# A row of 1/rms carried to all partitions by a store and a broadcast load, and new orders of the gates, slot 0 and the own stage

## The chip, the cores and the metric

One Trainium2 chip, 8 cores, one program on all of them. The metric is the device time of the slowest core in microseconds. The cores don't exchange data: each owns 256 of the 2048 prompt tokens and 16 sample tokens, and recomputes the recurrence over all tokens before its own.

## The reference

One layer of a streaming encoder: a token mixer with two parallel groups behind one input projection, then a gated feed-forward net, each with a residual, and a final norm.

```
def rms_norm(x, g):
    return x * rsqrt(mean(x * x, -1) + EPS) * g
...
    p = rms_norm(x, norm1) @ w_in            # 1024 -> 3080: u_a, v_a, q, k, v, z, beta, a
    y_a = rms_norm(gelu(u_a) * (W_s_masked @ gelu(v_a) + b_s))
    q, k, v = silu(causal_conv(qkv, width 4)); q, k = l2norm(q), l2norm(k)
    beta = sigmoid(b);  g = -exp(a_log) * softplus(a + dt_bias)
    # gated delta rule, 4 heads of 128, in chunks of 64 tokens:
    M = beta * (k k^T) * decays (strictly lower);  u, w = solve(M + I, [v*beta, k*beta*exp(cumsum g)])
    delta = u - w S;  o = q_dec S + attn delta;  S = exp(g_last) S + k_dec^T delta
    y_b = rms_norm(o) * silu(z)
    x = x + concat(y_a, y_b) @ w_o
    x = x + (silu(h2 @ w_gate) * (h2 @ w_up)) @ w_down      # h2 = rms_norm(x), 1024 -> 2816 -> 1024
    y = rms_norm(x, final_norm)
```

What the change is about is the first norm. The factor 1/rms of a token scales every column of its projection, so the kernel projects the raw tokens and multiplies by the factor when it empties the bank. Tokens lie along the free dimension there, and the factor is needed as a row of 256 values that is the same on all 128 partitions.

## The kernel before, in words

**Tiles and stages.** Tokens come in macro tiles of 256. In stage 0 a core loads the key and value weights, splits them into two fp32r parts (`kv_high` on ScalarE, `kv_low` on VectorE, L1624) and projects macro tile 0 to keys and values: 8 blocks of 128 channels, each in two halves of 12 matmuls (`project`, L1989 to L1991, three products for the two parts). Then slots s = 0 to 8 follow. In slot s the unit s (tile s; 7 is the core's own tile, 8 the samples) goes through its keys (`silu`, `turn_keys`, `keys_keys`), its gates, and the inverses of its triangular chunks. These begin with 16x16 blocks, which POOL solves by 15 substitutions of two operations each (L1097, L1101), after the blocks went through a scratch tensor in memory (SP `diagonals`, L959 and L965; back with `inverse_out`, L982 and L987); TensorE then doubles the blocks to 32, 64 and 128 (`level16_...` to `level64_...`) in the next slot, where the unit's delta rule (`solve_state`, `solve`, `update`, `state`) runs as well. In the gaps of this chain TensorE runs the 16 half blocks of the next tile's projection, in the last slots those of q, v_a, u and z. Two banks take projections in turn, and a half-finished pair is held up when VectorE has not emptied the bank of the item before the last (`cin`, L1584).

**The factor.** For tile 0 it is made by TensorE. For tile m ≥ 1, ScalarE squares a copy of the tokens that lies with tokens along the partitions (`x_sums`, L1189: two passes with sums, then Ln and Exp) and has `r_tok`, 128x2. At the start of the slot that projects tile m, `x_scale(m)` turns it: TensorE multiplies `r_tok`, broadcast along the columns, by the identity into the bank `r_rows` (L2018), and ScalarE copies the last four columns of the old row (the halo, L1217) and the 256 new ones (L1221) to the one buffer `r_x`. `ba_project` (L1587) and every emptying of a projection bank (L1584) read it; of a key or value block VectorE then does the last tap (`keep`, L1610) and three more (L1635).

**The order** is written out by hand. `steps()` yields one list of steps, and each engine runs those for which it has a handler, in that order; SP is such an engine and issues all loads and stores. `f()` puts the next half block of the projections, `sub(n)` the next n substitutions, `late_taps` and `late_muls` the emptying work that VectorE still owes. Waits are on semaphores and made by the handlers themselves.

In slot 0 the list has: scale, loads of the next tile, decays, silu, turn_keys, keys_keys, the gates of unit 1 (`gates`), products, the gate sums (`sums`, for which POOL spreads the gates, L1080), diagonals, four parts of splitting the next tile (POOL L1064) with a half block each, all 15 substitutions, keys_decayed, inverse_out, turn_values, x_sums(2). In a steady slot the gates of the next unit stand between `solve_state` and `solve`, their sums behind `solve`.

**The end of the recurrence.** In the own slot (7) and the last slot (8) the sample unit and the own outputs are done beside q, v_a, u and z. The gMLP result and the recurrent one make y, which is split in two parts (`y_split`: the high part on ScalarE, the low part of the gMLP half on POOL, L1127, the rest on VectorE), and `mix_half` projects it with w_o. After it come the feed-forward net and the last norm, which use the front of `r_x` for their own factors.

Of the kernel before, what the change touches and what calls it, by code (L numbers as in the profile page):

```python
# [18 lines left out]
P = 128  # L19
# [76 lines left out]
def steps():  # L96
# [100 lines left out]
    for i, b in enumerate(macro_blocks()):  # L197
# [3 lines left out]
        if i + 3 < KC:  # L201
            add("kv_high", i + 3)
        if i == 2:
            add("gates", 0)
# [3 lines left out]
        if i + 2 < KC:  # L208
            kv_low(i + 2)
# [13 lines left out]
    for s in range(SAMPLE + 1):  # L223
# [46 lines left out]
        if last_slot:  # L270
# [19 lines left out]
            sub(3)  # L290
            f()
            add("level64_lx", OWN_U)
            sub(3)
# [72 lines left out]
        if s == 0:  # L366
# [239 lines left out]
def build(nc, d):  # L606

    with nc.cleanup_on_exit(), ExitStack() as ctx:
# [105 lines left out]
        fold_half = sb("fold_half", [P, 2, 2 * H_B])  # L714
# [9 lines left out]
        r_x = sb("r_x", [P, OW])  # L724
        sum_tok, r_tok = sb("sum_tok", [P, PAIR + 1]), sb("r_tok", [P, PAIR + 1])
# [16 lines left out]
        square_sum = junk[:].rearrange("p a b -> p (a b)")  # L742
        state_p, state_s = sb("state_p", [P, H_B, P]), sb("state_s", [P, H_B, P])
# [74 lines left out]
        names = """consts_loaded consts_ready neg_a_exp masks_ready masks_r x_loaded sq_ready parts_pe ln_x rstd_ready rows_pe r_halo r_ready xt_loaded  # L818
# [10 lines left out]
            y_ready y_hi_ready y_lo_ready gmlp_lo_ready w_hi_ready w_lo_ready res_loaded mix_done x1_ready x1n_ready  # L829
# [62 lines left out]
        def _(sp):  # L892
# [31 lines left out]

            def kv_load(i):
# [91 lines left out]
            run(dict(setup=setup, gates_load=gates_load, scratch_zero=scratch_zero, x_load=x_load, xt_load=xt_load,  # L1017
# [5 lines left out]
        def _(pool):  # L1023
            def setup():
# [30 lines left out]
                step(pool.memset(r_x[:], 1.0))  # L1055
# [67 lines left out]
            def y_split(part):  # L1123
                if part == 0:
                    pool.wait_ge(s["y_hi_ready"], 1)
                    for c in range(G_A):
                        pool.tensor_tensor(y_lo[:, c], y[:, c], y_hi[:, c].bitcast(F32), ALU.subtract)\  # L1127
                            .then_inc(s["gmlp_lo_ready"], 1)

# [9 lines left out]
            def down(k, half):  # L1139
# [6 lines left out]
                else:  # L1146
# [3 lines left out]
                     sums=gates_spread, substitute=substitute, decay_mask=decay_mask, w_split=w_split, y_split=y_split, mix_split=mix_split,  # L1150
# [3 lines left out]
        def _(act_):  # L1154
# [34 lines left out]
            def x_sums(m):  # L1189
# [9 lines left out]
                act_.wait_ge(s["rows_pe"], m)  # L1199
# [5 lines left out]
            def x_scale(m):  # L1205

                act_.wait_ge(s["rows_pe"], m + 1)
                if m == 0:
                    act_.wait_ge(s["masks_ready"], 1)
                    act_.activation(r_x[:, 0:NW], r_rows[:, 0:NW], ACT.Ln, bias=eps[:], scale=1.0 / (Q32 * D_MODEL))\  # L1210
                        .then_inc(s["r_halo"], 1)
                    act_.wait_ge(s["r_halo"], 2)
                    act_.activation(r_x[:, 0:NW], r_x[:, 0:NW], ACT.Exp, scale=-0.5).then_inc(s["r_ready"], 1)
# [3 lines left out]
                act_.activation(r_x[:, 0:HALO], r_x[:, UT:NW], ACT.Copy).then_inc(s["r_halo"], 1)  # L1217
                act_.wait_ge(s["r_halo"], m + 2)
                if m == OWN_U:
                    act_.activation(r_x[:, OW - ST:], r_rows[:, UT:UT + ST], ACT.Copy)  # L1220
                act_.activation(r_x[:, HALO:NW], r_rows[:, 0:UT], ACT.Copy).then_inc(s["r_ready"], 1)  # L1221
# [37 lines left out]
            def keep(m, b):  # L1259

                if m < OWN_U:
                    return
# [225 lines left out]
            def rsqrt_of(bank, count):  # L1488
                act_.wait_ge(s["ss1_pe"], count)
                act_.activation(r_x[:, 0:TOK], bank[:, 0:TOK], ACT.Ln, bias=eps[:], scale=1.0 / D_MODEL)\  # L1490
                    .then_inc(s["ln_1"], 1)
                act_.wait_ge(s["ln_1"], count)
                act_.activation(r_x[:, 0:TOK], r_x[:, 0:TOK], ACT.Exp, scale=-0.5).then_inc(s["r1_ready"], 1)
# [38 lines left out]
        def _(dve):  # L1532
# [7 lines left out]
            def copied_masks():  # L1540
# [4 lines left out]
                dve.tensor_tensor(fold_half[:], quarters[:, 0:2, 0:2 * H_B], quarters[:, 2:4, 0:2 * H_B], ALU.add)\  # L1545
# [33 lines left out]
            def scaled_to(to, item, m, columns):  # L1579
# [4 lines left out]
                return dve.tensor_tensor(to, pr[item % 2][:, 0:columns.stop - columns.start], r_x[:, columns], ALU.mult)\  # L1584
# [14 lines left out]
            def keep(m, b):  # L1599
                c = conv_no(m, b)  # L1600
                scaled_conv(number["project", (m, b)], c, m)
                if m == OWN_U:
                    return
# [299 lines left out]
            def y_split(part):  # L1903
                if part == 0:
                    return
# [36 lines left out]
            def hidden_silu(c):  # L1942
                dve.wait_ge(s["gate_pe"], c + 1)
                dve.wait_ge(s["r1_ready"], 1)
                dve.tensor_tensor(t_gate[c % 2], ps[2 + 2 * (c % 2)][:, 0:TOK], r_x[:, 0:TOK], ALU.mult)\
# [535 lines left out]
```

## Time and profile before

| what | value |
|---|---|
| median of 3 runs | 745.1 us (737.08, 745.1, 746.79) |
| the profiled execution | 746.79 us |
| its span, slowest core (core 2) | 745.1 us |
| spans of the eight cores | 730.7 to 745.1 us |
| mean granted TensorE clock | 0.958 (core 2) to 0.973 (core 6) |
| TensorE, VectorE, ScalarE, POOL busy on core 2 | 670.0, 490.6, 390.0, 223.7 us |
| the chain that ended last | PE 64%, DVE 18%, issue 6%, ACT 6%, POOL 4%, DMA 1% |

An execution's time is a little longer than the span, which runs from the first to the last instruction of the slowest core. PE is TensorE, DVE VectorE, ACT ScalarE, POOL GpSimd, SP SyncE, whose work is only the issue of DMAs. In the timeline a row gives the start, the duration of the merged instructions, the engine, the line, output and inputs, the shape and the count; a bracket gives the idle time of the engine ahead of it and what ended this. Lines are those of the kernel before. A slot takes some 40 to 50 us; slot 0 begins near 50 us, slot 1 near 90, slot 3 near 190, the last slot near 430.

### The profile page before, as it was taken

What the parts mean: (1) busy time and instruction counts of PE and PEld (TensorE: products, weight loads), DVE (VectorE), ACT (ScalarE), POOL (GpSimd) and SP (SyncE); (2) the same over time, 40 slices, a digit from 0 to 9 for tenths busy, and PEclk for the clock granted to TensorE, in tenths of its full rate; (3) what the DMA queues carried; (4) which work ended last, traced back from release to release, by engine and by line L of the source; (5) the groups of instructions that cost most, each with busy time, mean ns of one, the idle gap of its engine ahead of it and who ended that gap; (6) DMA issues with size and microseconds to landing.
All of it is one profiled execution on the core that took longest, in us unless ns stands there. A gap on an engine that the chain in (4) does not pass through costs nothing.

```text
span 745.1 us, 16946 instructions; the slowest of 8 cores (730.7 to 745.1 us)
## 1 busy us (share of the span) xinstructions
PE 670.0 (90%) x6726; PEld 638.2 (86%) x6726; DVE 490.6 (66%) x1043; ACT 390.0 (52%) x886; POOL 223.7 (30%) x409
## 2 busy tenths in 40 slices
PE   3787869989999899999989888997999999999995
PEld 2777769979889898899988778877999999999995
DVE  5886827849688496685767647468966666665441
ACT  5726582473754737536376473355554444445431
POOL 3203722525155251360466763144400000000000
PEclk9999978999999899899999999899999999999998
DMA  8512060120302103001033232116655555566431
GB/s 250 163 47 78 6 166 12 36 92 12 126 12 56 73 13 133 11 12 59 11 97 98 85 97 86 31 32 191 181 170 172 183 168 179 172 207 202 160 117 60
DMA packets 55479, 75.58 MB, mean 101 GB/s; under 512 B 38216, under 2 KB 40392, under 8 KB 53608
## 3 DMA queue, kind: packets, MB, share of 16 engines
q1 hardware_dynamic: 55400, 74.50, 33.3%
q8 instruction: 53, 0.87, 0.5%
q14 instruction: 26, 0.21, 0.1%
HBM read 71.07 MB, written 3.42 MB: 100 GB/s over the span
## 4 chain that ended last, share of the span: by engine, by line
PE 64%; DVE 18%; issue 6%; ACT 6%; POOL 4%; DMA 1%; DVEq 0%; SPq 0%; ACTq 0%; POOLq 0%
PE bank L1989 16%; PE bank L1991 15%; PE bank L1990 15%; DVE work L1635 3%; PE bank L2124 3%; PE bank L2201 2%; PE bank L2243 2%; PE bank L2111 2%; POOL block_inv_sb L1101 2%; POOL block_tmp_sb L1097 1%; PE bank L2090 1%; DVE work L1789 1%; PE bank L2179 1%; DVE kv L1624 1%; DVE kv L1923 1%
## 5 line engine op out<-in xcount | busy, mean ns | idle before, releaser
L1989 PE MATMUL bank<-x,kv 128*128 128x260 f32 (+3 forms) x1048 | 316.8, 302 | 27.3 <-DVE kv L1624 11.7
L1991 PE MATMUL bank<-x,kv 128*128 128x260 f32 (+3 forms) x1048 | 305.1, 291 | 0.0
L1990 PE MATMUL bank<-x,kv 128*128 128x260 f32 (+3 forms) x1048 | 304.9, 291 | 0.0
L1989 PEld LDWEIGHTS bank<-x,kv 128*128 128x128 f32 x1048 | 202.5, 193 | 34.1 <-DVE kv L1624 11.7
L1990 PEld LDWEIGHTS bank<-x,kv 128*128 128x128 f32 x1048 | 202.9, 194 | 0.6 <-issue 0.2
L1991 PEld LDWEIGHTS bank<-x,kv 128*128 128x128 f32 x1048 | 202.6, 193 | 0.0
L1635 DVE SCALAR_TENSOR_TENSOR work<-cin_sb,cols_sb,work 128x256 f32<-128x256 f32 (+1 forms) x204 | 121.4, 595 | 11.1 <-ACT cin_sb L1253 5.3
L1923 DVE TENSOR_TENSOR kv<-kv 128x1024 fp32r<-128x1024 f32 (+1 forms) x68 | 89.5, 1326 | 58.6 <-ACT kv L1479 58.5
L1479 ACT ACTIVATE kv<-kv 128x1024 fp32r<-128x1024 f32 (+1 forms) x80 | 89.4, 1117 | 15.3 <-PE bank L1991 12.8
L1097 POOL TENSOR_TENSOR block_tmp_sb<-block_in_sb,block_inv_sb 64x15 f32<-64x15 f32 (+7 forms) x120 | 37.7, 314 | 85.4 <-DMA block_in_sb<-blocks 76.6
L1120 POOL TENSOR_TENSOR kv<-kv 128x256 fp32r<-128x256 f32 x56 | 42.2, 784 | 63.4 <-ACT kv L1479 61.2
L1064 POOL TENSOR_TENSOR x<-x 128x520 fp32r<-128x520 f32 (+1 forms) x24 | 31.4, 1310 | 92.0 <-ACT x L1233 92.0
L1080 POOL TENSOR_TENSOR work<-upto_sb,g_parts_sb 128x512 fp32r<-128x512 f32 x32 | 35.5, 1109 | 51.8 <-DVE g_parts_sb L1680 49.7
L1989 PE MATMUL bank<-work,kv 128*128 128x272 f32 x176 | 50.7, 288 | 0.0
L1991 PE MATMUL bank<-work,kv 128*128 128x272 f32 x176 | 50.6, 288 | 0.0
L1990 PE MATMUL bank<-work,kv 128*128 128x272 f32 x176 | 50.5, 287 | 0.0
L1101 POOL TENSOR_TENSOR block_inv_sb<-block_inv_sb,block_tmp_sb 64x15 f32<-64x15 f32 (+7 forms) x120 | 40.6, 338 | 9.4
L1145 POOL COPY cin_sb<-x 128x272 f32<-128x272 f32 x1 | 0.4, 410 | 142.1 <-ACT x L1513 142.1
L1337 ACT ACTIVATE work<-bank,gates_sb 128x128 f32<-128x128 f32 x64 | 17.4, 384 | 39.3 <-PE bank L2243 39.3
L1505 ACT ACTIVATE work<-x 128x272 fp32r<-128x272 f32 x22 | 9.5, 431 | 47.4 <-DVE x L1954 47.4
L1989 PEld LDWEIGHTS bank<-work,kv 128*128 128x128 f32 x176 | 33.1, 188 | 0.0
L1990 PEld LDWEIGHTS bank<-work,kv 128*128 128x128 f32 x176 | 33.1, 188 | 0.0
(262 smaller groups left out, 1079.2 us busy)
## 6 DMA issues: line engine op xcount, KB each, us to landing
kv<-w_items SPq DMA_DIRECT2D x66, 512.0 KB, 4.2
kv<-w_down SPq DMA_DIRECT2D x16, 704.0 KB, 4.3
x<-x_tokens SPq DMA_DIRECT2D x7, 1024.0 KB, 8.9
x<-x_prefix SPq DMA_DIRECT2D x6, 1040.0 KB, 7.1
work<-w_kv SPq DMA_DIRECT2D x8, 512.0 KB, 7.7
x<-x_own SPq DMA_DIRECT2D x1, 1120.0 KB, 5.5
out_y<-x SPq DMA_DIRECT2D x4, 272.0 KB, 2.2
x<-x_prefix SPq DMA_DIRECT2D x4, 260.0 KB, 6.8
```

The costliest lines, as they stand in the source:

```text
L1064: pool.tensor_tensor(per_chunk(x_lo[m % 2], n)[:, own], per_chunk(xin, n)[:, own], per_chunk(x_hi[m % 2], n)[:, own].bitcast(F32), ALU.sub ...
L1080: pool.tensor_tensor(to[0:rows, i, own], each(upto[0:rows, 0:rows], e // 2), wide(g_parts[0:rows, i, own].bitcast(F32), rows), ALU.mult)\
L1097: pool.tensor_tensor(part, block_in[own, 0:l, l:l + 1].to_broadcast([n, l, r]), block_inv[own, l:l + 1, l:].to_broadcast([n, l, r]), ALU.m ...
L1101: pool.tensor_tensor(above, above, part, ALU.subtract).then_inc(s["block_step"], 1)
L1120: last = pool.tensor_tensor(lo[:, own], raw_of(i)[:, own], hi[:, own].bitcast(F32), ALU.subtract)
L1479: act_.activation(split_of(i)[0], raw_of(i), ACT.Copy).then_inc(s["w_hi_ready"], 1)
L1635: dve.scalar_tensor_tensor(out=to[:, 0:n], in0=cin[:, c % 2, 1 + t:1 + t + n], scalar=cols[:, at:at + 1], in1=to[:, 0:n], op0=ALU.mult, op ...
L1923: dve.tensor_tensor(lo, raw_of(i), hi.bitcast(F32), ALU.subtract).then_inc(s["w_lo_ready"], 1)
L1989: pe.matmul(out, w_h, x_h, start=start, stop=False)
L1990: pe.matmul(out, w_h, x_l, start=False, stop=False)
L1991: return pe.matmul(out, w_l, x_h, start=False, stop=stop)
L2124: last = pe.matmul(heads(gb[i], rows, rows)[:, h], k, k, start=True, stop=True)
```

## The change

The row goes another way: SP stores `r_tok` (two values of each partition, 256 in all) to a scratch tensor in memory and loads this row, broadcast to all partitions, into one of two buffers `r_x[m % 2]`. The step `x_sums(m)`, until now ScalarE's alone, thereby has an SP part, at the same place of the list. TensorE's `x_scale` and ScalarE's 256-column copy go; ScalarE still copies the four halo columns from the other buffer and now waits for the transfer first. `level32_xlx` needs no wait for the row any more. In stage 0 the last tap of tile 0 goes from VectorE to ScalarE. y's first low part goes from POOL's four operations to one of VectorE. The rest is order: in stage 0, slot 0, the steady slots, the own slot and the last one.

```diff
 # stage 0 (in the loop over blocks)
             add("kv_high", i + 3)
+        if i + 2 < KC:
+            kv_low(i + 2)
         if i == 2:
             add("gates", 0)
...
         kv_block(0, b, 1)
-        if i + 2 < KC:
-            kv_low(i + 2)
 # last slot
-            sub(3)
             f()
             add("level64_lx", OWN_U)
-            sub(3)
+            sub(6)
...
-            add("state", OWN_U, 1)
             add("out_sums", OWN_U, 0)
             f()
             add("y_split", 0)
+            add("state", OWN_U, 1)
...
             add("residual_load")
-            f()
             add("out_norm", OWN_U, 0)
             add("out_norm", SAMPLE, 0)
             add("out_norm", OWN_U, 1)
+            f()
 # slot 0
             add("keys_keys", 0)
-            add("gates", 1)
-            late_taps()
-            f()
             add("products", 0)
-            add("sums", 1)
+            add("keys_decayed", 0)
             f()
             add("diagonals", 0)
             add("inverse_start", 0)
+            add("gates", 1)
+            f()
+            add("turn_values", 0)
+            add("sums", 1)
+            f()
             add("negated", 1)
             subs += substitution(0)
+            sub(15)
             for part in range(X_PARTS):
                 weigh(prepared, part)
                 split_part()
                 f()
-            sub(15)
-            add("keys_decayed", 0)
-            f()
             add("inverse_out", 0)
-            add("turn_values", 0)
             f()
             add("x_sums", prepared)
 # steady slots and own slot
         late_taps(1)
-        add("gates", nxt)
         held_taps()
         chain("solve", 0)
+        add("gates", nxt)
         f()
-        sub(15)
-        add("sums", nxt)
+        if not own_slot:
+            sub(15)
         chain("update", 0)
         chain("state", 0)
+        add("sums", nxt)
         add("negated", nxt)
+        if own_slot:
+            sub(15)
 # buffers
-        r_x = sb("r_x", [P, OW])
+        r_x = [sb("r_x0", [P, TOK]), sb("r_x1", [P, OW])]
 # SP
+            def x_sums(m):
+                r_rows_d, done, more = d["r_rows"], 32 * (m - 1), 16 if m == OWN_U else 0
+                sp.wait_ge(s["rstd_ready"], m)
+                sp.dma_start(r_rows_d[m, 0:UT].rearrange("(i p) -> p i", p=P), r_tok[:, 0:PAIR],
+                             allow_slow_non_contiguous=True).then_inc(s["r_moved"], 16)
...
+                sp.wait_ge(s["r_moved"], done + 16 + more)
+                if m > 1:
+                    sp.wait_ge(s["pr_free"], number["project", (m - 2, blocks[-1])] + 1)
+                    sp.wait_ge(s["r_ready"], m)
+                sp.dma_start(r_x[m % 2][:, HALO:NW], r_rows_d[m:m + 1, 0:UT].to_broadcast([P, UT])).then_inc(s["r_moved"], 16)
...
 # ScalarE, x_sums
-                act_.wait_ge(s["rows_pe"], m)
+                past(act_, s["r_moved"], 32 * (m - 2) + 16 if m > 1 else 0)
 # ScalarE, x_scale
-                act_.wait_ge(s["pr_free"], number["project", (m - 1, blocks[-1])] + 1)
+                act_.wait_ge(s["r_moved"], 32 * m + (32 if m == OWN_U else 0))
                 act_.wait_ge(s["r_ready"], m)
...
-                act_.activation(r_x[:, HALO:NW], r_rows[:, 0:UT], ACT.Copy).then_inc(s["r_ready"], 1)
+                act_.activation(r_x[m % 2][:, 0:HALO], r_x[(m - 1) % 2][:, UT:NW], ACT.Copy).then_inc(s["r_ready"], 1)
 # ScalarE and VectorE, keep
-                if m < OWN_U:
+                if 0 < m < OWN_U:
                     return
...
-                if m == OWN_U:
+                if m in (0, OWN_U):
                     return
 # POOL, y_split (its four operations); VectorE, y_split
-                if part == 0:
-                    return
 # TensorE
-            def x_scale(m):
...
             def level32_xlx(u):
                 pe.wait_ge(s["lx32_ready"], u + 1)
-                pe.wait_ge(s["r_ready"], min(u + 2, OWN_U) + 1)
...
-                pe.wait_ge(*((s["y_lo_ready"], 2) if half else (s["gmlp_lo_ready"], G_A)))
+                pe.wait_ge(s["y_lo_ready"], 3 if half else 1)
```

## Rows read from the trace of the kernel before

**Rows 1.** The page's head and its section of busy times, core 2.

```profile
span 745.1 us, 16946 instructions; the slowest of 8 cores (730.7 to 745.1 us)
...
PE 670.0 (90%) x6726; PEld 638.2 (86%) x6726; DVE 490.6 (66%) x1043; ACT 390.0 (52%) x886; POOL 223.7 (30%) x409
```

**Rows 2.** Timeline of PE, early: start, us, form, xcount, [idle before <-releaser].

```profile
34.26 0.59 PE L1989 MATMUL bank<-x,kv 128*128 128x260 f32 x1 [3.42 <-DVE cin_sb L1584]
...
55.72 0.55 PE L2111 MATMUL bank<-ident_sb,work 128*128 128x128 f32 x3 [0.68 <-ACT work L1278]
...
68.93 0.39 PE L1989 MATMUL bank<-x,kv 128*128 128x260 f32 x1 [2.80 <-DVE cin_sb L1584]
...
78.74 1.54 PE L2111 MATMUL bank<-ident_sb,work 128*128 128x128 f32 x6 [2.97 <-ACT work L1337]
...
96.92 0.77 PE L2111 MATMUL bank<-ident_sb,work 128*128 128x128 f32 x5
...
106.07 0.26 PE L2158 MATMUL bank<-x_sb,work 32*32 32x32 f32 x2 [4.88 <-issue]
```

**Rows 3.** Timeline of PE, a steady slot, last slot, output projection.

```profile
219.03 0.71 PE L2243 MATMUL bank<-delta_sb,work 128*128 128x128 f32 x4 [1.07 <-DVE delta_sb L1798]
...
430.28 0.28 PE L2090 MATMUL bank<-x,after_r_sb 16*16 16x64 f32 x2 [4.54 <-POOL x L1080]
...
452.46 0.73 PE L2187 MATMUL bank<-work,x_lx_sb 64*64 64x64 f32 x9 [2.43 <-DVE x_lx_sb L1754]
...
505.55 0.36 PE L1989 MATMUL bank<-x,kv 128*128 128x272 f32 x1 [2.24 <-POOL x L1127]
```

**Rows 4.** Timeline of DVE in stage 0.

```profile
26.01 0.17 DVE L1658 TENSOR_TENSOR small_sb<-bank,cols_sb 128x8 f32<-128x8 f32 x1 [1.62 <-ACT small_sb L1286]
...
30.35 2.06 DVE L1624 TENSOR_TENSOR kv<-work,kv 128x1024 fp32r<-128x1024 f32 x1
...
46.81 0.48 DVE L1635 SCALAR_TENSOR_TENSOR work<-cin_sb,cols_sb,work 128x256 f32<-128x256 f32 x1
```

**Rows 5.** Timeline of ACT: r of tiles 1 and 5, row copy.

```profile
37.33 0.20 ACT L1203 ACTIVATE r_tok_sb<-r_tok_sb 128x2 f32<-128x2 f32 x1
...
51.28 0.39 ACT L1221 ACTIVATE r_x_sb<-bank 128x256 f32<-128x256 f32 x1
...
220.62 0.20 ACT L1203 ACTIVATE r_tok_sb<-r_tok_sb 128x2 f32<-128x2 f32 x1
```

**Rows 6.** Timeline of SP's DMA issues: inverse_out, slots 0 and 3.

```profile
90.59 0.83 SPq L982 DMA_DIRECT2D inverses<-block_inv_sb  x2
...
230.29 1.89 SPq L982 DMA_DIRECT2D inverses<-block_inv_sb  x2
```

**Rows 7.** DMA issues: transfer, queue, count, KB each, median us to landing.

```profile
xt_sb<-inverses SPq DMA_DIRECT2D x8, 128.0 KB, 2.8
...
inverses<-block_inv_sb SPq DMA_DIRECT2D x16, 32.0 KB, 1.9
...
work<-x_sample SPq DMA_DIRECT2D x1, 64.0 KB, 8.5
```

**Rows 8.** Timeline of POOL: first and last of slot 0's 30 substitution operations.

```profile
77.93 0.40 POOL L1097 TENSOR_TENSOR block_tmp_sb<-block_in_sb,block_inv_sb 64x15 f32<-64x15 f32 x1
...
90.35 0.21 POOL L1101 TENSOR_TENSOR block_inv_sb<-block_inv_sb,block_tmp_sb 64x15 f32<-64x15 f32 x1
```

**Rows 9.** Windows (us; PE, PEld, DVE, ACT, POOL; PEclk; DMA; GB/s), and queues' section.

```profile
103.00:105.00 2.00, 0.00 (x0) 0.00 (x0) 0.00 (x0) 0.30 (x1) 0.00 (x0) 0.50 1.00 320
...
q8 instruction: 53, 0.87, 0.5%
```

**Rows 10.** Timeline of PE: a row product and what follows it.

```profile
190.88 0.61 PE L2018 MATMUL bank<-ident_sb,r_tok_sb 128*128 128x128 f32 x4
...
191.42 0.87 PE L2034 MATMUL bank<-x,ba_w_sb 128*32 128x260 f32 x12
```

**Rows 11.** Timeline of POOL: the samples' gate parts.

```profile
429.08 1.15 POOL L1080 TENSOR_TENSOR x<-upto_sb,g_parts_sb 16x32 fp32r<-16x32 f32 x4
```

More of the change, by code:

```diff
@@ L723, in build @@
         tails = sb("tails", [P, 12, 2 * (CONV_W - 1)])
-        r_x = sb("r_x", [P, OW])
-        sum_tok, r_tok = sb("sum_tok", [P, PAIR + 1]), sb("r_tok", [P, PAIR + 1])
+        r_x = [sb("r_x0", [P, TOK]), sb("r_x1", [P, OW])]
+        r_norm = r_x[0]
+        sums_and_roots = sb("sums_and_roots", [P, 2, PAIR + 1])
+        sum_tok, r_tok = sums_and_roots[:, 0], sums_and_roots[:, 1]
         cin = sb("cin", [P, 2, OW])
@@ L923, in xt_load @@
                     sp.dma_start(x_tok_s, d["x_sample"]).then_inc(s["xt_loaded"], 16)
+            def x_sums(m):
[3 more added lines that the diff above has]
+                             allow_slow_non_contiguous=True).then_inc(s["r_moved"], 16)
+                if m == OWN_U:
+                    sp.dma_start(r_rows_d[m, UT:UT + ST].rearrange("(p i) -> p i", i=1), r_tok[0:ST, PAIR:PAIR + 1],
+                                 allow_slow_non_contiguous=True)\
+                      .then_inc(s["r_moved"], 16)
+                sp.wait_ge(s["r_moved"], done + 16 + more)
[3 more added lines that the diff above has]
+                sp.dma_start(r_x[m % 2][:, HALO:NW], r_rows_d[m:m + 1, 0:UT].to_broadcast([P, UT])).then_inc(s["r_moved"], 16)
+                if m == OWN_U:
+                    sp.dma_start(r_x[m % 2][:, OW - ST:], r_rows_d[m:m + 1, UT:UT + ST].to_broadcast([P, ST]))\
+                      .then_inc(s["r_moved"], 16)
             def kv_load(i):
@@ L1015, in finish @@
                 sp.wait_ge(s["v_stored"], 16)
-            run(dict(setup=setup, gates_load=gates_load, scratch_zero=scratch_zero, x_load=x_load, xt_load=xt_load,
+            run(dict(setup=setup, gates_load=gates_load, scratch_zero=scratch_zero, x_load=x_load, xt_load=xt_load, x_sums=x_sums,
                      kv_load=kv_load, w_load=w_load, diagonals=diagonals,
@@ L1054, in setup @@
                 step(pool.memset(x64[:], 0.0))
-                step(pool.memset(r_x[:], 1.0))
+                step(pool.memset(r_x[0][:], 1.0))
+                step(pool.memset(r_x[1][:], 1.0))
                 step(pool.memset(sum_tok[:], 0.0))
@@ L1121, in w_split @@
                     last.then_inc(s["w_lo_ready"], 1)
-            def y_split(part):
-                if part == 0:
[L1125 to L1128, printed above, removed]
             def mix_split(k):
@@ L1149, in _ @@
             run(dict(setup=setup, x_split=x_split,
-                     sums=gates_spread, substitute=substitute, decay_mask=decay_mask, w_split=w_split, y_split=y_split, mix_split=mix_split,
+                     sums=gates_spread, substitute=substitute, decay_mask=decay_mask, w_split=w_split, mix_split=mix_split,
                      down=down))
@@ L1489, in rsqrt_of @@
                 act_.wait_ge(s["ss1_pe"], count)
-                act_.activation(r_x[:, 0:TOK], bank[:, 0:TOK], ACT.Ln, bias=eps[:], scale=1.0 / D_MODEL)\
+                act_.activation(r_norm[:, 0:TOK], bank[:, 0:TOK], ACT.Ln, bias=eps[:], scale=1.0 / D_MODEL)\
                     .then_inc(s["ln_1"], 1)
                 act_.wait_ge(s["ln_1"], count)
-                act_.activation(r_x[:, 0:TOK], r_x[:, 0:TOK], ACT.Exp, scale=-0.5).then_inc(s["r1_ready"], 1)
+                act_.activation(r_norm[:, 0:TOK], r_norm[:, 0:TOK], ACT.Exp, scale=-0.5).then_inc(s["r1_ready"], 1)
             def ffn_norm():
@@ L1583, in scaled_to @@
                 emptied_in_order(dve, item)
-                return dve.tensor_tensor(to, pr[item % 2][:, 0:columns.stop - columns.start], r_x[:, columns], ALU.mult)\
+                return dve.tensor_tensor(to, pr[item % 2][:, 0:columns.stop - columns.start], r_x[m % 2][:, columns], ALU.mult)\
                           .then_inc(s["pr_free"], 1)
@@ L1968, in finish @@
                 for own in OUT_PARTS:
-                    dve.tensor_tensor(x1[:, own], x1[:, own], over_chunks(r_x[:, 0:TOK], own), ALU.mult)\
+                    dve.tensor_tensor(x1[:, own], x1[:, own], over_chunks(r_norm[:, 0:TOK], own), ALU.mult)\
                        .then_inc(s["out_ready"], 1)
@@ L2008, in square_fold @@
                 pe.matmul(r_rows[:, 0:NW], ones[:], square_sum[:, 0:NW], start=True, stop=True).then_inc(s["rows_pe"], 1)
-            def x_scale(m):
-                if m == 0:
-                    return
-                pe.wait_ge(s["masks_ready"], 1)
-                pe.wait_ge(s["rstd_ready"], m)
-                past(pe, s["r_ready"], m)
-                past(pe, s["delta_ready"], PAIR * (m - 2))
-                for i in range(PAIR):
-                    last = pe.matmul(r_rows[:, i * P:(i + 1) * P], r_tok[:, i:i + 1].to_broadcast([P, P]), ident[:],
-                                     start=True, stop=True)
-                if m == OWN_U:
-                    last = pe.matmul(r_rows[:, UT:UT + ST], r_tok[0:ST, PAIR:PAIR + 1].to_broadcast([ST, P]),
-                                     ident[0:ST, 0:ST], start=True, stop=True)
-                last.then_inc(s["rows_pe"], 1)
             def ba_project(m):
@@ L2373, in finish @@
                 pe.matmul(db[1][:, 0:TOK], ones[:], sq_2[(KC - 1) % 2], start=False, stop=True).then_inc(s["ss1_pe"], 1)
-            run(dict(square_sums=square_sums, square_fold=square_fold, x_scale=x_scale, ba_project=ba_project, project=project, own_project=own_project, gates=gates_, sums=sums,
+            run(dict(square_sums=square_sums, square_fold=square_fold, ba_project=ba_project, project=project, own_project=own_project, gates=gates_, sums=sums,
                      decays=decays, turn_keys=turn_keys, keys_keys=keys_keys, turn_values=turn_values,
@@ L2395 @@
     out_v=((ST, D_A), "ExternalOutput"),
+    r_rows=((OWN_U + 1, UT + ST), "Internal"),
     blocks=((E8, P, Q32), "Internal"), inverses=((E8, P, Q32), "Internal"),
```

23 lines of the change are left out of this document (9 added, 14 removed).

## The prediction

> **What bounds the kernel now.** I read the head of the page first: the slowest core spans 745.1 us and its TensorE is busy for 670.0 of them [rows 1], so 75.1 us are without a matmul. Everything that can be won lies in these, in matmuls that are no longer issued, and in stretches at the lower clock. I followed the chain that ended last, which is mostly TensorE itself, and then went through TensorE's instructions in order of time for those with an idle time before them; the releaser behind each is what a change must bring earlier. On the other seven cores the same places show.
>
> Three kinds stand out. In stage 0 and slot 0, TensorE waits for VectorE and ScalarE: 3.42 us at 34.26, 2.80 at 68.93 and 2.97 at 78.74 [rows 2]. In slot 1 it stops for 4.88 us at 106.07 with the releaser "issue": nothing in the program holds it. In the window before its end TensorE executes nothing, the DMA engines are fully busy (share 1.00, 320 GB/s), and the queue list has a queue of 53 instruction packets [rows 9]; I read it as instructions that come late behind the loads that SP issues at the slot's start. In the steady slots the waits are short, as the 1.07 us for `delta` at 219.03; larger ones come back at the end of the recurrence: 4.54 us at 430.28 on POOL's gate parts, 2.43 at 452.46 on VectorE, 2.24 at 505.55 on POOL's low part of y [rows 3].
>
> **The change part by part.** The sum is made against the profiled execution, 746.8 us (its span of 745.1 and 1.7 around it). That is 0.2% above the median of the three runs, 745.1, and I carry the difference over to the median.
>
> 1. *Stage 0.* `kv_low` (2.06 us on VectorE) moves ahead of the gates and taps, into a time in which VectorE idles for 1.62 us [rows 4]. It no longer delays the emptying that TensorE waits for at 34.26. VectorE is still the later engine, so I keep about 1.5 of the 3.42 us: −1.9 (0 to −3.4).
>
> 2. *The first row.* The last-tap product `keep` of stage 0 goes from VectorE to ScalarE, in ScalarE's list ahead of `x_sums(1)`. Before, ScalarE ran ahead of VectorE and had r at 37.5 [rows 5]. Now it must follow VectorE to block 5, whose taps start at 46.81 [rows 4]; r comes at about 47.9. The row then takes a store and a load. Nearest rows: a 32 KB store to scratch lands in 1.9 us and a load back in 2.8 [rows 7]; with 0.3 us between them, the estimate is 5 us. The row is there at 52.9. Before, the copy from the bank ended at 51.67 (51.28 + 0.39) [rows 5], and 4.05 us later (decays, table load, silu) TensorE began to turn the keys, at 55.72 [rows 2]. With 0.2 us for the four halo columns, the new keys come at 56.8 to 57.2: net +1.1 after the 1.9 us that I gained ahead of it have been eaten (−1.5 if the row hides, +2.5 if its two transfers take half as long again).
>
> 3. *Slot 0.* Products and decayed keys come earlier, the gates later. The waits of 2.80 and 2.97 us give way to one of about 2.7 us where TensorE needs the gates for the sums (they now follow the products, so VectorE has about the same list ahead of them); the blocks of slot 0 end about 3 us earlier. The substitutions now precede the splits on POOL, so `inverse_out(0)`, which stands after them on SP, goes out earlier as well: they took 77.93 to 90.56 = 12.6 us [rows 8], and SP's scratch store followed at 90.59 [rows 6]. With a start at about 73 they end near 86. But SP's row of `x_sums(2)` is queued behind that store: SP also waits there for the store to land, and the row's own store follows at about 88. With 5 us the row lands near 93, and ScalarE, VectorE and the projections' emptying at the start of slot 1 wait for it. The same four us from row to keys as in slot 0 put the turn of slot 1's keys at 97, where it was before, 96.92 [rows 2]. What slot 0 wins is thus given back by the row: cumulative 0 (−3 to +2), which takes in the terms of 1 and 2.
>
> 4. *Slot 1's stop.* The loads of slot 1 don't depend on the row and go out about 3 us earlier, while TensorE reaches the stopping place at the same time. The instructions come earlier by as much: 4.88 − 2.8 = 2.1 us are left, −2.8 (0 to −4.9; the 3 us less a little for the loads' own spread). By the Trainium skill, "Runtime: NRT & Kernel Launch", section "Instruction fetch mechanics", the crossing of an instruction block is mostly hidden; by that the stop would not be a fetch at all, would not shrink, and the sum would be −4.8 instead of −7.6. The trace speaks rather for the fetch, since the window has no other releaser and no free DMA time.
>
> 5. *The removed product.* Each of the slots 2 to 6 loses two row products of TensorE, 0.54 us (190.88 to 191.42) [rows 10]: 5 × 0.54 = −2.7. Slots 0 and 1 are counted above. ScalarE loses a 0.39 us copy per slot, off the path. In steady slots the row costs nothing: r is ready at 220.82 [rows 5], SP is free until `inverse_out` at 230.29 [rows 6], and 5 us of row fit into those 9.5. If that cover were gone, SP's `inverse_out`, and behind it the 16-blocks' solve of the next slot, would be late by the rest.
>
> 6. *The order of the gates in steady slots.* VectorE does the gates of the next slot after the solve, so `delta`, for which TensorE waits 1.07 us at 219.03 [rows 3], can come earlier; the state that follows ends on the same VectorE work. Taken as 0 (0 to −0.7 in each of 6 slots; no loss, as the same work stands in the list).
>
> 7. *Own slot.* POOL does the gate parts of the samples ahead of its last 15 substitutions, not behind them. The 4.54 us at 430.28 go, but the substitutions end 1.15 us later, the time of the parts' four operations [rows 11], and the level-16 product of the last slot, with a store, a load and a transposition behind the substitutions, now stops TensorE instead. Taken as 0 (+1.2 to −4.5).
>
> 8. *Last slot.* `level64_lx` before three substitutions, the own state behind y's low part: −1.1 of the 2.43 us at 452.46 (0 to −2.4). y's low part goes from four POOL operations to one on VectorE: −1.0 of the 2.24 us at 505.55 (0 to −2.2); VectorE's list is full there, so I take half.
>
> 9. *The rest.* Instruction packets of other slots shift against the load bursts: 0, with +5 for one new stop like slot 1's, and ±3 for the clock.
>
> Sum: 0 (1 to 3) − 2.8 − 2.7 + 0 + 0 − 1.1 − 1.0 = −7.6 us. 746.8 − 7.6 = 739.2 for a profiled execution, 745.1 − 7.6 = **737.5 us** on the median (−1.0%).
>
> **The rivals.**
> *A, the rows come in time.* If a small row is stored and loaded in about 3 us, or the lists have more slack than I see, the waits named above go for good: 1.9 (stage 0) + 3.1 (2.80 + 2.97 less a remaining 2.7) + 1.0 (keys no longer late) + 2.8 + 3.8 (seven products) + 4.5 + 2.4 + 2.2 = 21.7, so 723 us. For it: in five of seven slots the row has 9.5 us. Against it: the two critical rows, of slots 0 and 1, are issued only just before they are needed.
>
> *B, the row chain is long.* The mechanism is the pair of transfers on SP, a store of 256 single values of 4 bytes and a broadcast to 128 partitions behind it; ScalarE, VectorE and so the two projection banks wait for it at the start of slots 0 and 1. A chain of L us costs 2 × (L − 5) there; from L = 16 also the steady slots pay, as 9.5 us of cover and the rest of the slot end then. At 16 us the time is 745.1 − 7.6 + 22 = 759.5, the point from which it is slower by 2%; at 18 it would be 763 plus the steady slots' share, about 770. For it: inside a burst a 64 KB load took 8.5 us to land [rows 7]. Against it: both transfers of a chain of 17 us would have to be as slow as that, and at these places SP's scratch transfers land in 1.9 to 2.8 us. The Trainium skill speaks for it: "DMA: Bandwidth & Descriptors", section "Specifications", states that a DMA below 512 bytes does a read-modify-write; no row here shows what 4-byte writes cost.
>
> *C, nothing moves.* The late gates, POOL and the fetch stops take the place of the waits, one for one: 745 us. For it: five waits of the same size have different releasers, and the terms above already give most of slot 0 back.
>
> **How the numbers follow.** Forecast case 0.57 (own range 731 to 746: bounds of the terms taken with their signs mixed), A 0.20, C 0.15, B 0.08. The limits of ±2%, about what a measurement of this kernel tells from no change, lie at 730.2 and 760.0. Faster: A and some 0.08 of the forecast case whose terms 3, 4 and 7 all fall well, 0.28. Slower: B, 0.08. Within: 0.64. The range reaches from 721, where A with a little less is left out, to 752, C with one new stop of 5 us and a bad clock; about 0.07 below and 0.1 above are left out.
>
> **What would show it.** In the changed profile: no row products on TensorE; its stop in slot 1 at about 2 us; keys of slot 0 turned near 57 and those of slot 1 near 97; a wait of ScalarE at the start of slots 0 and 1 whose releaser is the row's transfer, and none in slots 2 to 6; the first wait of the last slot at the level-16 product instead of the samples' sums. Wrong would be: a row that lands in 3 us or in 8 (terms 2 and 3), a stop in slot 1 of unchanged length (4), or the waits of the last slots unchanged or gone altogether (7 and 8).

## The result: 10% slower

The changed kernel takes 819.9 us (median of 10 runs, 816.3 to 822.2), the kernel before 742.2 beside it: a ratio of **1.105, 95% interval 1.101 to 1.108**. Forecast were 737.5 us, and 721 to 752 as the range. Comparisons leave disturbed runs out, so a ratio can differ a little from that of two medians.

The page of after, its slowest core (core 0): span, busy times, the chain that ended last by engines and by lines.

```profile
span 816.1 us, 16885 instructions; the slowest of 8 cores (805.8 to 816.1 us)
...
PE 671.2 (82%) x6696; PEld 636.5 (78%) x6696; DVE 482.2 (59%) x1036; ACT 390.5 (48%) x886; POOL 222.2 (27%) x406
...
PE 48%; DMA 22%; DVE 12%; ACT 6%; issue 5%; POOL 5%; SPq 1%; DVEq 0%; ACTq 0%; POOLq 0%
PE bank L1999 12%; PE bank L2001 11%; PE bank L2000 11%; DMA inverses<-block_inv_sb 7%; DMA r_rows<-sums_and_roots_sb 6%; DMA r_x_sb<-r_rows 4%; DMA xt_sb<-inverses 3%; PE bank L2119 2%; DVE work L1647 2%; POOL block_inv_sb L1124 2%; POOL block_tmp_sb L1120 2%; PE bank L2106 2%; ACT x L1209 1%; PE bank L2173 1%; DVE kv L1933 1%
```

TensorE is as busy as before (671.2 against 670.0 us [rows 1]), but 145 us of the span are without a matmul, not 75. The chain now lies on DMA for 22%, where it lay for 1%, and by line it names three transfers: the row's store (6%), the row's load (4%), and the inverses' scratch store (7%), which the change did not touch.

The row's transfers on two neighbouring cores, in SP's timeline and ScalarE's (start, duration, instruction). First core 0: store, load and first use in slot 0; then, at the end of slot 1, store and load of the row for slot 2 (tile 3), the inverses' store and the load behind it.

```profile
46.64 0.38 SPq L932 DMA_DIRECT2D r_rows<-sums_and_roots_sb  x1
53.47 0.33 SPq L942 DMA_DIRECT2D r_x_sb<-r_rows  x1
...
69.26 0.20 ACT L1233 ACTIVATE r_x_sb<-r_x_sb 128x4 f32<-128x4 f32 x1 [19.81 <-DMA r_x_sb<-r_rows]
...
157.51 0.38 SPq L932 DMA_DIRECT2D r_rows<-sums_and_roots_sb  x1
165.06 0.34 SPq L942 DMA_DIRECT2D r_x_sb<-r_rows  x1
165.50 0.91 SPq L1004 DMA_DIRECT2D inverses<-block_inv_sb  x2
179.85 0.38 SPq L1009 DMA_DIRECT2D xt_sb<-inverses  x1
```

Then core 1 in slot 0.

```profile
47.45 0.38 SPq L932 DMA_DIRECT2D r_rows<-sums_and_roots_sb  x1
63.22 0.33 SPq L942 DMA_DIRECT2D r_x_sb<-r_rows  x1
...
69.53 0.21 ACT L1233 ACTIVATE r_x_sb<-r_x_sb 128x4 f32<-128x4 f32 x1 [19.26 <-DMA r_x_sb<-r_rows]
```

SP issues the load once the store has landed, so the distance from store to load is the store: 6.8 us on core 0, 15.8 on core 1. The load then takes 15.8 us on core 0 and 6.3 on core 1. Both chains come to 22 us and end at the same moment. The pairs 2 and 3, 4 and 5, 6 and 7 show the same in slot 0: one core 7 to 10 and 11 to 15, the other 15 to 16 and 6 to 7. It looks as if the second store waits for the first, and the first core's load for the second store. Over all slots and cores the same split shows: of the 28 loads that run while the neighbour's store is under way, 25 take 11.3 to 16.9 us until ScalarE's first use, and the other 28 take 4.7 to 7.4. At the end of slot 1 the inverses' store, issued 0.4 us behind the row's load, lands only about when the load does: 14.3 us later, where 1.9 was usual [rows 7].

Where TensorE pays, core 0: the turn of slot 0's keys, and the level-16 product at the start of slots 1 and 4; then the two groups of waits that add up all of them (total, times, longest).

```profile
72.86 1.97 PE L2106 MATMUL bank<-ident_sb,work 128*128 128x128 f32 x8 [20.76 <-ACT work L1290]
...
130.59 1.05 PE L2134 MATMUL bank<-x_sb,lt_sb 32*32 32x16 f32 x64 [20.97 <-DVE x_sb L1750]
...
296.74 1.05 PE L2134 MATMUL bank<-x_sb,lt_sb 32*32 32x16 f32 x64 [9.73 <-DVE x_sb L1750]
...
PE bank L2134 <- DVE x_sb L1750: 66.7, 8, 21.0
...
PE bank L2106 <- ACT work L1290: 20.8, 1, 20.8
```

66.7 + 20.8 = 87.5 us, where the same two groups had 3.3 us before. That is somewhat more than the 78 us that the kernel lost: the orders gave a part back. The wait costs the clock too. The windows of the first two stops (us; busy PE, PEld, DVE, ACT, POOL; granted clock; DMA share; GB/s):

```profile
53.00:73.00 20.00, 0.14 (x1) 0.14 (x2) 2.49 (x6) 3.71 (x6) 0.00 (x0) 0.59 0.62 92
...
113.00:131.00 18.00, 0.41 (x31) 0.42 (x35) 2.15 (x5) 3.00 (x5) 0.00 (x0) 0.55 0.73 93
```

With TensorE idle the granted clock goes to its lower level (0.50, which is 1.2 GHz; the windows' means are 0.59 and 0.55), and it is still 0.50 in the first 4 us after each stop (73 to 77, 131 to 135), when TensorE is busy again nearly all the time. The DMA engines count as 62 and 73% busy while they move only 92 GB/s; in the window of [rows 9] the full share moved 320.

### The profile page after: what moved, and what is told of

Its sections match the earlier page's. It is cut to its first block, busy times and chain, and to the rows that moved or that the text cites. A ratio compares the mean times of both kernels' runs of the same rounds, so it can differ in the third digit from the quotient of the medians.

```text
span 816.1 us, 16885 instructions; the slowest of 8 cores (805.8 to 816.1 us)
## 1 busy us (share of the span) xinstructions
PE 671.2 (82%) x6696; PEld 636.5 (78%) x6696; DVE 482.2 (59%) x1036; ACT 390.5 (48%) x886; POOL 222.2 (27%) x406
## 4 chain that ended last, share of the span: by engine, by line
PE 48%; DMA 22%; DVE 12%; ACT 6%; issue 5%; POOL 5%; SPq 1%; DVEq 0%; ACTq 0%; POOLq 0%
PE bank L1999 12%; PE bank L2001 11%; PE bank L2000 11%; DMA inverses<-block_inv_sb 7%; DMA r_rows<-sums_and_roots_sb 6%; DMA r_x_sb<-r_rows 4%; DMA xt_sb<-inverses 3%; PE bank L2119 2%; DVE work L1647 2%; POOL block_inv_sb L1124 2%; POOL block_tmp_sb L1120 2%; PE bank L2106 2%; ACT x L1209 1%; PE bank L2173 1%; DVE kv L1933 1%
## 5 line engine op out<-in xcount | busy, mean ns | idle before, releaser
L1647 DVE SCALAR_TENSOR_TENSOR work<-cin_sb,cols_sb,work 128x256 f32<-128x256 f32 (+1 forms) x204 | 118.4, 580 | 11.3 <-ACT cin_sb L1265 4.0
L2134 PE MATMUL bank<-x_sb,lt_sb 32*32 32x16 f32 x512 | 7.7, 202 | 66.7 <-DVE x_sb L1750 66.7
L2134 PEld LDWEIGHTS bank<-x_sb,lt_sb 32*32 32x32 f32 x512 | 6.9, 137 | 68.4 <-DVE x_sb L1750 68.4
L1596 DVE TENSOR_TENSOR ba_sb<-bank,r_x_sb 128x260 f32<-128x260 f32 (+1 forms) x8 | 3.4, 430 | 69.9 <-ACT r_x_sb L1233 69.9
L2106 PE MATMUL bank<-ident_sb,work 128*128 128x128 f32 (+1 forms) x136 | 23.4, 328 | 21.4 <-ACT work L1290 20.8
```

Source lines behind the costliest of these rows:

```text
L1647: dve.scalar_tensor_tensor(out=to[:, 0:n], in0=cin[:, c % 2, 1 + t:1 + t + n], scalar=cols[:, at:at + 1], in1=to[:, 0:n], op0=ALU.mult, op ...
L2106: last = pe.transpose(heads(hb[i], rows, P)[:, h], x[:, h, conv_cols[i]], ident[:])
```

## The experiments

**Row or orders?** Theory 1: the two transfers cost it all. Theory 2: the new orders do. The first kernel puts the product back into the changed kernel, the second puts the transfers into the kernel before.

```diff
 # product kept: SP's x_sums goes, TensorE's x_scale comes back
-                act_.wait_ge(s["r_moved"], 32 * m + (32 if m == OWN_U else 0))
+                act_.wait_ge(s["rows_pe"], m + 1)
+                act_.activation(r_x[m % 2][:, HALO:NW], r_rows[:, 0:UT], ACT.Copy).then_inc(s["r_ready"], 1)
 # row only: steps(), keep and y_split are those of before
```

> The changed kernel with TensorE's row product and ScalarE's 256-column copy put back in place of the store and the broadcast load; both buffers of r_x, all new orders, keep on ScalarE and y's low part on VectorE stay. Theory 1 (the two transfers cost it all: on core 0 ScalarE waits 108.6 us for them in total, and the inverses' stores queue behind them): 733 to 743 us, so within 1.5% of the kernel before, and no wait over 5 us on TensorE in slots 0 to 6. Theory 2 (the new orders cost a large part: slot 0's substitutions ahead of the splits, keep on ScalarE ahead of the squares): 765 us or more. My prediction's terms without the transfers, 1, 3, 4, 7 and 8, give 745 - 1.9 - 3 - 2.8 - 2.1 = about 735.

> The kernel before with the two transfers and the two buffers alone; the order of all steps, keep and y's split are those of before. Theory 1: 800 to 825 us; the first row is hidden here, since r of tile 1 is ready at 37.5 instead of 46.6 us, so up to 15 us less than the changed kernel's 820 if slot 0's stop is the first row's alone. Theory 2: 740 to 765 us.

Measured: product kept 736.6 us, **0.987 (0.980 to 0.993)**; row only 806.3 us, **1.082 (1.077 to 1.088)**. Theory 2 is out. The row alone makes the loss, and the orders, with what goes with them, are worth 1.3%. That the changed kernel is 14 us slower still than the row only, orders included, goes with the first row: it is in use at 56 to 61 us where r is ready early, at 68 to 71 in the changed kernel. On core 0 of the row only, the turn of slot 0's keys waits 5.5 us, where the changed kernel had 20.8:

```profile
59.91 0.69 PE L2114 MATMUL bank<-ident_sb,work 128*128 128x128 f32 x2 [5.53 <-ACT work L1296]
```

No run shows where the orders' 1.3% went beside that.

**What of the load?** Theory 1a: it is slow because one place is read 128 times. 1b: because the row was just written in 4-byte pieces, or by the packets' size.

```diff
-sp.dma_start(r_x[m % 2][:, HALO:NW], r_rows_d[m:m + 1, 0:UT].to_broadcast([P, UT]))
+sp.dma_start(r_x[m % 2][:, HALO:NW], d["x_tokens"][m - 1][:, 0:UT])                          # distinct rows
+sp.dma_start(r_x[m % 2][:, HALO:NW], d["x_tokens"][m - 1][0:1, 0:UT].to_broadcast([P, UT]))  # an input's row
```

> The changed kernel, with the broadcast load replaced by a load of the same size whose 128 rows of 1 KB lie 8 KB apart in the input of tokens (the factors are then not the right ones). In the changed kernel the 128 reads of one and the same 1 KB take 12 to 15 us from issue to landing. Theory 1a (reading one place 128 times, on eight cores, is what is slow): the load lands in 2 to 4 us, and the time falls to 765 to 785 us. Theory 1b (it is slow because the row was just written in 4-byte pieces, or because 1 KB packets are slow anyway): above 805 us.

> The changed kernel, with the load still a broadcast of one 1 KB row to 128 partitions, but of a row of the input of tokens that nothing ever writes (the factors are then not the right ones). Theory 1a (one place read 128 times): no change, 810 to 825 us, the load still 12 to 15 us. Theory 1b by the write just before: the load lands in 2 to 4 us and the time falls to 765 to 785 us. If both this and the run with 128 separate rows stay, the size of the packets or the queue is the cause.

Measured: distinct rows 788.6 us, 1.059 (1.053 to 1.066); an input's row 792.5 us, 1.067 (1.060 to 1.074). Neither theory holds as it was put. Both loads are faster than the row's own: free of a neighbour's store, the first use follows 2.2 to 6.0 us after the issue with distinct rows (median 3.8), 2.8 to 6.4 with one input row (4.4), 4.7 to 7.4 with the row just written (6.1). That is some 30 us in all, and more than 40 remain, since the store is still 7 to 16 us long. Beside that store the load was the smaller half, and I had expected it to be all of it.

**What of the store?** With the distinct rows to load, the store alone is varied: 4-byte values 512 or 64 bytes apart, or both values of a partition as one write of 8 bytes.

```diff
-sp.dma_start(r_rows_d[m, 0:UT].rearrange("(i p) -> p i", p=P), r_tok[:, 0:PAIR],
+sp.dma_start(d["r_far"][m].rearrange("(i p) w -> p i w", p=P)[:, :, 0], r_tok[:, 0:PAIR],  # w = 128, w = 16
+sp.dma_start(r_rows_d[m, 0:UT].rearrange("(p i) -> p i", i=PAIR), r_tok[:, 0:PAIR],         # pairs
```

> As the run with 128 distinct rows to load (788.6 us, store 7 to 16 us until the load may go, load 2.2 to 13 us), but the 256 values of 4 bytes are stored 512 bytes apart in a tensor of their own, not side by side in one 1 KB row (the factors are not the right ones here either). Theory S1 (the store is slow because its 4-byte writes fall into the same few lines of memory, one after another): the store lands in 2 to 3 us, the neighbour core is no longer held up, the chain takes about 5 us and the time falls to 735 to 750 us. Theory S2 (each write of 4 bytes costs the same wherever it goes): no change, 785 to 792 us.

> As the run with the values stored 512 bytes apart (store to load 1.6 us in steady slots, 0.997 of before), but 64 bytes apart (the factors are not the right ones). If writes hold each other up only within 64 bytes, nothing changes: store to load 1.6 to 2.5 us, a ratio of 0.99 to 1.005. If they do within some hundred bytes, the store takes 4 to 15 us again and the ratio is 1.03 to 1.06.

> As the run with 128 distinct rows to load, but the store writes the two values of a partition side by side: 128 writes of 8 bytes into the same 1 KB row instead of 256 of 4 bytes (the order of the row is then another, and the factors are not the right ones). If each write costs by itself (256 in about 7 us: 27 ns each), the store of one core takes 3.5 to 4.5 us, of the second of a pair 7 to 8, and the time falls to 755 to 772 us. If the cost goes by the lines touched or is fixed for the transfer, the store stays at 7 us and the time at 785 to 792 us.

Measured: 512 bytes apart **0.997 (0.994 to 1.001)**; 64 bytes apart 742.8 and 747.1 us in two runs beside 742.9 for the kernel before (no interval); pairs 1.014 (1.003 to 1.025). SP's timeline of core 3, store and load of the row for slot 3, with values 512 bytes apart:

```profile
165.95 0.38 SPq L932 DMA_DIRECT2D r_far<-sums_and_roots_sb  x1
167.56 0.36 SPq L942 DMA_DIRECT2D r_x_sb<-x_tokens  x1
```

and with pairs:

```profile
173.83 0.34 SPq L932 DMA_DIRECT2D r_rows<-sums_and_roots_sb  x1
177.09 0.35 SPq L942 DMA_DIRECT2D r_x_sb<-x_tokens  x1
```

The same 256 values of 4 bytes land in 1.6 us in the steady slots when no two share 64 bytes (at either spacing), and take 7 when 16 do. Half as many writes into the same kilobyte take 3.3, and in slot 0 the second core of each pair needs 5.8 to 7.8 us where the first needs 2.9 to 3.1. So the store costs by the number of writes that meet in the same 64 bytes, and not by their being small. Spacings between 8 and 64 bytes were not run, so the stretch within which writes meet may be shorter than 64. By the Trainium skill, "DMA: Bandwidth & Descriptors", section "Specifications", a DMA below 512 bytes does a read-modify-write; by that alone the spread values should have been as slow, and they were not, so here it is not the size below 512 bytes that sets the price.

**Does the store cost when nobody waits for the row?** The kernel with the product kept, plus the store of single values and SP's wait for it.

```diff
+                sp.wait_ge(s["rstd_ready"], m)
+                sp.dma_start(r_rows_d[m, 0:UT].rearrange("(i p) -> p i", p=P), r_tok[:, 0:PAIR], ...)
+                sp.wait_ge(s["r_moved"], done + 16)
```

> The kernel with the row product kept (0.987 of before), plus the changed kernel's store of 256 single values and SP's wait for it at the same places; there is no load, and nothing uses what is stored. If the store holds SP and with it inverse_out, or holds other transfers in memory, it costs without anyone waiting for the row: with 7 us for the first core of a pair and 15 for the second against a cover of 9.5 us in steady slots, 3 to 6 us in each of slots 2 to 6 and 5 to 10 us in slot 1, 755 to 775 us. If only the wait for the row costs (ScalarE's in the changed kernel): 733 to 743 us.

Measured: 775.4 and 782.4 us in two runs (no interval), beside 742.9 for the kernel before and 732.2 for the product kept on the same chip. By the faster run it costs some 43 us, although nothing waits for the row. A part of that may be the clock: it was 0.91 to 0.92 on four of the cores, and the other four, at 0.95 to 0.96, span 757 to 766 us. Core 3, SP's timeline at the start of slot 1, and TensorE's:

```profile
91.89 0.58 SPq L932 DMA_DIRECT2D r_rows<-sums_and_roots_sb  x1
106.70 0.35 SPq L906 DMA_DIRECT2D ws_t_sb<-ws_t  x1
...
106.41 0.80 PE L2155 MATMUL bank<-lx_sb,xt_sb 32*32 32x16 f32 x42 [6.26 <-issue]
```

SP cannot issue the slot's loads for 14.8 us. And TensorE stops for 6.26 us with the releaser "issue", though the loads that I took for the cause of such a stop have not gone out; it goes on 0.3 us before SP, freed by the end of the store, issues its next load. Instruction packets seem to wait behind the store as well; this is read from the times, and no run separated it. Nor did a run put the row's transfers on another engine's queue, so how much comes from SP's waiting and how much from the memory stays open.

**Is an earlier row free?** Tiles 3 to 7 have their squares, store and load moved to the slot's start, behind turn_keys.

```diff
         add("turn_keys", u)
+        if prepared is not None:
+            add("x_sums", prepared)
+            if prepared < OWN_U:
+                add("xt_load", prepared + 1)
```

> The changed kernel with the squares, the store and the load of tiles 3 to 7 put about 25 us earlier in their slots, behind turn_keys, with the tokens' copy loaded a slot earlier; the rows of tiles 1 and 2 stay where they are. If the wait for the rows and the inverses' stores behind them are the cost, slots 1 to 6 no longer have their waits of 8 to 14 us at the level-16 product, only slots 0 and 1 pay their 20 us each, and the time is 770 to 785 us. If the traffic itself costs, wherever it stands: 805 us or more.

Measured: 845.1 us, 1.128 (1.122 to 1.134); the gain that I expected did not come, and the number lies on the other side: the traffic costs in this place too. SP's waits for the blocks' first scratch store, core 1 of this kernel:

```profile
SPq L989 <- DMA blocks<-m_sb: 62.4, 8, 16.8
```

and in the kernel before:

```profile
SPq L965 <- DMA blocks<-m_sb: 15.8, 8, 3.4
```

The row's transfers left the inverses' way (SP waits 11.1 us in all for the inverses' store here, 51.6 in the changed kernel) and got into that of the blocks, the start of the same chain. Of the two places tried in a slot with two scratch round trips, neither is free; others were not tried.

**A store that fits.** One VectorE operation transposes 32 x 32 blocks, so that the row lies in 8 runs of 128 bytes. In the mixed kernel, tiles 1 and 2 have TensorE's product, and only 3 to 7 go this way; the product-kept kernel ran again beside it.

```diff
+                dve.transpose(r_turned, r_wide).then_inc(s["r_flat"], 1)
...
+                for i in range(PAIR):
+                    sp.dma_start(r_rows_d[m, i * P:(i + 1) * P].rearrange("(q c) -> q c", c=Q32), after[i:P:Q32, Q32:2 * Q32])\
```

> The changed kernel with one more VectorE operation: it transposes 32 x 32 blocks, so that the 256 values lie in 8 runs of 32 (two rows in each of four groups of partitions), and the store writes 8 runs of 128 bytes; the broadcast load and all orders stay, nothing is left out. Theory: the store then lands in about 2 us and the load in 3 to 6, a chain of 5 to 8 us as my prediction assumed; the time is 735 to 755 us. Rival (the broadcast load of one row holds the neighbour core as well, whatever was stored): 765 us or more.

> Rows of tiles 1 and 2 by TensorE's product, those of tiles 3 to 7 by VectorE's transposition, the store of 8 runs of 128 bytes and the broadcast load; all new orders. Nothing is left out. If the 7.5 us chain is covered by the 9.5 us in steady slots, the five products are won and slots 0 and 1 don't wait: 0.5 x 5 = 2.7 us less than with all products kept, a ratio of 0.980 to 0.986 to the kernel before. Rival (the chain delays inverse_out or the added VectorE work shows): 0.987 to 0.995.

> The kernel with the row product kept once more, for the comparison with the mixed one on the same chip: 0.983 to 0.991 of the kernel before.

Measured: turned store **0.997 (0.992 to 1.002)**; mixed 0.983 (0.976 to 0.990); product again 0.982 (0.972 to 0.993). The turned store in slot 0 on core 3, SP's and ScalarE's timelines:

```profile
47.84 1.22 SPq L934 DMA_DIRECT2D r_rows<-after_sb  x2
50.09 0.34 SPq L942 DMA_DIRECT2D r_x_sb<-r_rows  x1
...
55.76 0.21 ACT L1234 ACTIVATE r_x_sb<-r_x_sb 128x4 f32<-128x4 f32 x1 [4.55 <-DMA r_x_sb<-r_rows]
```

The chain is 7.9 us (2.3 for the store, 5.7 for the load), the steady slots hide it, and slots 0 and 1 still wait. With a store that fits, the broadcast of one row costs no more than the 128 distinct rows behind the spread store did, 0.997 in both: that load is dear beside the slow store and not by itself. So the row by DMA is possible, but not better: the 2.7 us of the five products that the mixed kernel saves don't show, and intervals of this width could not show them. The best kernels have the product, in all slots or in the first two, at 1.3 to 1.8% below the kernel before. That is less than the 2% of a clear difference, though none of the intervals reaches 1. It comes by the orders, keep on ScalarE and y's low part on VectorE together; no run separates these.

## Why the prediction was wrong

**The step that failed is the 5 us of term 2**, which terms 3 and 5 took over. Measured: 22.6 us in slot 0 (46.64 to 69.26). I had priced the store by the inverses' scratch store, 1.9 us [rows 7]. It was near in kind, but its runs are the 16 floats of a block's row, 64 bytes each, and mine are single floats, 16 of which share such a place. I also had the writes of 4 bytes under rival B, and then gave the row of another write size more weight: 0.08 for what came. Term 3's row of tile 2 took 22.4 us (105.56 to 128.0, where the next use stands), term 5's 9.5 us of cover were exceeded by far, and the words "if that cover were gone" described the mechanism without a price.

**Rival B** came true in its mechanism and place, but its sum was too small. At 22 us it gives 745.1 − 7.6 + 34 = 771.5 and some for the steady slots; 820 came. The missing part is that the transfers not only come late but hold others up, as the run with the store alone shows: the inverses' store behind them (SP waits 51.6 us for it in all, 12.7 before), and the neighbour core's.

```profile
SPq L1009 <- DMA inverses<-block_inv_sb: 51.6, 8, 15.2
...
SPq L942 <- DMA r_rows<-sums_and_roots_sb: 49.6, 5, 17.2
```

```profile
SPq L987 <- DMA inverses<-block_inv_sb: 12.7, 8, 3.3
```

(the first two of after, the last of before.) In the runs: 1.105 to 1.059 by separate rows for the load, 1.059 to 0.997 by spreading the store; 34 and 46 us of 745. The shares hold for this order of removal only, since the one-row load behind the turned store costs nothing that can be measured.

**The other terms** can be read from the kernel with the product kept, core 0, TensorE's waits from stage 0 to the output projection:

```profile
32.49 0.39 PE L1985 MATMUL bank<-x,kv 128*128 128x260 f32 x1 [1.43 <-DVE cin_sb L1582]
...
65.05 0.47 PE L2080 MATMUL bank<-g_sb,after_sb 128*128 128x8 f32 x2 [2.64 <-DVE g_sb L1672]
...
89.60 0.39 PE L1985 MATMUL bank<-x,kv 128*128 128x260 f32 x1 [2.16 <-DVE cin_sb L1582]
...
99.82 0.26 PE L2154 MATMUL bank<-x_sb,work 32*32 32x32 f32 x2 [2.23 <-issue]
...
423.38 0.82 PE L2135 MATMUL bank<-x_sb,lt_sb 32*32 32x16 f32 x57 [4.81 <-DVE x_sb L1736]
...
446.54 1.23 PE L2213 MATMUL bank<-work 128*128 128x128 f32 x8 [1.97 <-DVE work L1787]
...
496.23 0.59 PE L1985 MATMUL bank<-x,kv 128*128 128x272 f32 x1 [3.91 <-POOL kv L1124]
```

and TensorE's waits for `delta` and for the state (total, times, longest), two lines of the kernel before and two of this one:

```profile
PE bank L2243 <- DVE delta_sb L1798: 5.9, 7, 1.1
PE bank L2201 <- DVE state_p_sb L1807: 1.2, 2, 0.9
...
PE bank L2239 <- DVE delta_sb L1796: 0.4, 1, 0.4
PE bank L2197 <- DVE state_p_sb L1805: 4.0, 7, 0.9
```

- Term 1: 1.43 us left of 3.42 [rows 2]; I had said 1.5.
- Term 3 without the row: 2.80 and 2.97 us gave way to 2.64; I had said 2.7. But a wait of 2.16 us for VectorE, which I did not have, stands at 89.60, here and on three other cores.
- Term 4: 2.23 us are left; I had said 2.1. But 4.88 was the longest of the eight cores' stops. They were 1.25 to 4.88 before (median 3.0) and are 1.85 to 2.50 now (2.1), so the term is −0.9 and not −2.8. By the Trainium skill, "Runtime: NRT & Kernel Launch", section "Instruction fetch mechanics", the crossing of an instruction block is mostly hidden; by that the stop would be no fetch and would not have shrunk. It shrank clearly on six cores and grew on one (1.25 to 2.23), which leaves open what it is.
- Term 5's product: no gain that can be measured (mixed against product kept), where I had 2.7 us; the mixed kernel adds the transposition and the transfers.
- Term 6: TensorE's waits for `delta` fall from 5.9 us in all to 0.4, and those for the state grow from 1.2 to 4.0: −2.7 together, where I had taken 0 out of 0 to −4.2. That the state ends on the same VectorE work was right for half of it.
- Term 7: 4.81 us at the level-16 product in place of 4.54 at the samples' sums [rows 3]; I had said 0.
- Term 8: 2.43 us gave way to 1.97 at another product, −0.5 (I had said −1.1), and 2.24 to 3.91 at another half of the projection's inputs: the wait on y's low part became one on the weights', which was there before with 2.3 us of its own, so −0.6 in place of −1.0.

Terms 1, 3, 4, 7 and 8 without the row made 735 us, written before that kernel ran; 736.6 came. That is in part luck: terms 3, 4 and 8 gave less than I had counted, and term 6 made up for it.

## What to carry to other kernels

Price a small transfer by a row of the same size of single write, not of the same number of bytes or the same route; if there is none, let the long end of the range decide whether the change can lose. Before a row or column of single floats goes to memory, turn it on chip into runs of 64 bytes or more. And ask of a slow transfer not only who waits for it, but who is queued behind it, on the same queue and on the neighbour core.

## What was not expected of the hardware

- 256 writes of 4 bytes into one kilobyte land after 7 us, the same 256 spread to 64 bytes apart after 1.6 in the steady slots.
- Neighbouring cores' stores of this kind follow one another (7 and 15 us), and other transfers of both, a load of 128 KB among them, wait until these are done. The pairing is read from the times of all eight cores; no run was made with one core of a pair alone.
- Free of a neighbour's store, a row that was just written and is read by 128 partitions at once arrives after 4.7 to 7.4 us (median 6.1), an input's row after 2.8 to 6.4 (4.4), 128 separate rows after 2.2 to 6.0 (3.8). Written in runs of 128 bytes it takes 5.2 to 6.2, so the single floats are not what makes this load longer.
